# Moving the addition of the two scan directions to GpSimd, the gelu product one step later, and the bf16 copy of the convolution to VectorE

**Profiler page.** How to read it: one execution, slowest core, us unless ns; L and a number is a source line. 1 busy time by engine, 2 the same in 40 slices (tenths; PEclk the granted TensorE clock), 3 DMA queues, 4 the chain that set the end, 5 groups by cost and what they waited for, 6 DMA issues and landing times.

```text
span 1427.4 us, 21377 instructions; the slowest of 8 cores (1421.8 to 1427.4 us)
## 1 busy us (share of the span) xinstructions
PE 1289.6 (90%) x7667; PEld 639.7 (45%) x7667; DVE 555.7 (39%) x932; ACT 548.2 (38%) x720; POOL 119.9 (8%) x229
## 2 busy tenths in 40 slices
PE   3799999956667999999999999998899999999996
PEld 2344444422223434444444444454666544444443
DVE  2411112347887521212333222258555443112234
ACT  3611111369996631111341112154688744111122
POOL 2111100001111100000001111110000010000000
PEclk9899999977777999999999999999899999999998
DMA  8999870217898954641338999950200347452002
GB/s 191 169 172 163 140 117 8 37 30 88 108 144 123 167 112 80 104 85 30 64 57 141 167 149 149 172 86 15 60 2 2 60 67 120 82 105 42 0 16 104
DMA packets 41662, 133.14 MB, mean 93 GB/s; under 512 B 7704, under 2 KB 10960, under 8 KB 41432
## 3 DMA queue, kind: packets, MB, share of 16 engines
q0 software_dynamic: 33168, 119.81, 52.1%
q1 hardware_dynamic: 7664, 11.73, 2.4%
q10 hardware_dynamic: 728, 0.23, 0.1%
HBM read 245.22 MB, written 6.32 MB: 176 GB/s over the span
## 4 chain that ended last, share of the span: by engine, by line
PE 76%; ACT 10%; DVE 7%; issue 5%; ACTq 1%; DMA 1%; DVEq 0%
PE pss L557 40%; PE pss L590 20%; PE pss L910 3%; PE pss L768 3%; PE pss L935 2%; PE pss L866 2%; PE pss L653 2%; ACT s_hT L1052 2%; DVE s_xn L1386 1%; PE pss L474 1%; PE pss L666 1%; ACT s_ra L1158 1%; ACT s_ra L1152 1%; ACT s_tm L1163 1%; ACT s_PT L1239 1%
## 5 line engine op out<-in xcount | busy, mean ns | idle before, releaser
L557 PE MATMUL pss<-s_hT,s_unit 128*128 128x512 bf16 x2816 | 617.3, 381 | 8.3 <-ACT s_hT L1052 5.4
L557 PEld LDWEIGHTS pss<-s_hT,s_unit 128*128 128x128 bf16 x2816 | 274.3, 98 | 339.1 <-issue 15.9
L590 PE MATMUL pss<-s_act,s_unit 128*128 128x512 bf16 x1408 | 308.6, 379 | 0.0
L1471 DVE TENSOR_TENSOR s_act<-s_sg,pss 128x512 bf16<-128x512 f32 x176 | 120.5, 687 | 468.8 <-PE pss L557 436.9
L1099 ACT ACTIVATE s_sg<-pss 128x512 f32<-128x512 f32 x176 | 104.4, 596 | 455.1 <-PE pss L557 455.0
L590 PEld LDWEIGHTS pss<-s_act,s_unit 128*128 128x128 bf16 x1408 | 137.2, 98 | 162.3
L1034 ACT ACTIVATE s_sq<-s_xT 128x512 bf16<-128x512 f32 x104 | 63.8, 628 | 274.9 <-DVE s_xT L1403 266.8
L1403 DVE SCALAR_TENSOR_TENSOR s_xT<-pss,s_coefg,s_xT 128x512 f32<-128x512 f32 x96 | 70.7, 749 | 208.0 <-PE pss L590 184.2
L1239 ACT ACTIVATE s_PT<-pss,s_maskb 128x1024 bf16<-128x1024 f32 x96 | 103.3, 1113 | 27.2 <-PE pss L910 26.3
L1902 POOL DMA_DIRECT2D s_unit<-ffn_w_gu x88 | 46.8, 540 | 520.9 <-PE pss L557 206.5
L653 PE MATMUL pss<-s_hT,s_unit 128*128 128x512 bf16 x256 | 67.9, 431 | 9.0 <-ACT s_hT L1052 7.4
(11 more groups left out here) (164 smaller groups left out, 848.9 us busy)
## 6 DMA issues: line engine op xcount, KB each, us to landing
s_unit<-ffn_w_gu POOLq DMA_DIRECT2D x88, 512.0 KB, 10.0
s_unit<-mod_w POOLq DMA_DIRECT2D x72, 512.0 KB, 12.0
s_unit<-ffn_w_down POOLq DMA_DIRECT2D x32, 704.0 KB, 8.0
s_xtok<-xin SPq DMA_DIRECT2D x8, 512.0 KB, 10.8
s_unit<-lru_w_in POOLq DMA_DIRECT2D x16, 256.0 KB, 6.3
y<-s_ytok SPq DMA_DIRECT2D x8, 512.0 KB, 3.3
s_unit<-att_w_qkv POOLq DMA_DIRECT2D x6, 512.0 KB, 16.2
s_unit<-lru_w_out POOLq DMA_DIRECT2D x4, 512.0 KB, 8.6
```

The source lines that it names most:

```text
L557: mm = PE.matmul(ps[b][:], sv[:, dc, g, :], hT[:, dc, half(tt)], start=(dc == 0), stop=(dc == DC - 1))
L590: mm = PE.matmul(ps[b][:], sv[:, fc, :], act[tt][:, fc, :], start=(fc == 0), stop=(fc == FC - 1))
L1471: DVE.tensor_tensor(out=act[tt][:, j, :], in0=sg[k % 4][:], in1=p[:], op=ALU.mult).then_inc(prod_at[f], 1)
```

**Starting point.**

| what | value |
|---|---|
| time, median of 3 runs | 1428.87 us (1428.07 to 1506.91) |
| the profiled execution, its time / span of its slowest core (core 5) | 1428.42 us / 1427.4 us |
| spans of the 8 cores, granted TensorE clock | 1421.8 to 1427.4 us, 0.952 to 0.958 |
| busy over the span: TensorE, VectorE, ScalarE, GpSimd | 90%, 39%, 38%, 8% |
| chain that ended last, by engine | TensorE 76%, ScalarE 10%, VectorE 7%, issue 5% |
| stretch 352 to 370 us (recurrent block), busy of 18 us: TensorE, VectorE, ScalarE | 14.03, 17.00, 16.44 us |
| stretch 370 to 388 us, the same | 10.38, 14.87, 16.01 us |
| stretch 424 to 442 us, the same; share of the DMA engines' time, rate | 11.39, 17.00, 16.81 us; 1.01, 151 GB/s |

**Computes.**

```python
def rglru_block(xn, w_in, conv_w, conv_b, gate_w, gate_b, lam, w_out, h0):
    xb, yb = jnp.split(xn @ w_in, 2, axis=-1)
    xc = centred_dwconv(xb, conv_w, conv_b)                 # 4 taps
    gl = ...                                                # xc times 64x64 blocks, 2 directions x 2 gates
    r, i = sigmoid(gl + gate_b)
    log_a = LRU_C * r * log_sigmoid(lam)
    a = exp(log_a)
    u = sqrt(-expm1(2.0 * log_a)) * (i * xc)
    hf, hf_last = linear_scan(a[0], u[0], h0[:, 0], False)
    hb, hb_last = linear_scan(a[1], u[1], h0[:, 1], True)
    y = (hf + hb) * gelu(yb)
    return y @ w_out, stack([hf_last, hb_last])
```

**Patch.** The addition of the two directions of chunks 0 to 6 is done by GpSimd, between its weight loads: each addition stands ahead of a certain load and waits for the scans of its chunk. The product with the gelu of these chunks is one VectorE instruction over 1,024 tokens, in the next chunk's step, after the convolution. Chunk 7 keeps both on VectorE. The bf16 copy moves from ScalarE to VectorE, right after the convolution's taps. A semaphore `y_at` counts finished products, and who reused `gy` or `iu` waits for it.

```diff
-        LRU_STEP, CONV_STEP = 9, 6
-        slot_done = {"lru tiles": [(lru_at, LRU_STEP * DC)],
+        LRU_STEP, CONV_STEP = 6, 6
+        slot_done = {"lru tiles": [(lru_at, LRU_STEP * DC), (y_at, 2 * DC)],
...
             def gelu(dc):
...
-                    ACT.wait_ge(lru_at, LRU_STEP * (dc - 3))
+                    ACT.wait_ge(y_at, 2 * (dc - 3))
...
-                ACT.wait_ge(conv_at, CONV_STEP * (dc + 1))
-                if dc >= 2:
-                    _, s_full, n = pair(("gate", (dc - 2) * 4 + 3))
-                    ACT.wait_ge(s_full, n)
-                ACT.activation(out=xcb[k][:], in_=xc[k][:], func=AF.Copy).then_inc(xcb_at, 1)
...
                         if dc >= 2 and d == 0 and gi == 0:
-                            ACT.wait_ge(lru_at, LRU_STEP * (dc - 1))
+                            ACT.wait_ge(y_at, 2 * (dc - 1))
...
+            def as_bf16(dc):
+                DVE.wait_ge(conv_at, CONV_STEP * (dc + 1))
+                if dc >= 2:
+                    b, n = banks.at["gate", (dc - 2) * 4 + 3]
+                    DVE.wait_ge(full[b], n + 1)
+                DVE.tensor_copy(out=xcb[dc % 2][:], in_=xc[dc % 2][:]).then_inc(xcb_at, 1)
...
-                DVE.wait_ge(lru_at, base + 6)
-                DVE.tensor_tensor(out=U[:, 0, :], in0=U[:, 0, :], in1=U[:, 1, :], op=ALU.add).then_inc(lru_at, 1)
-                DVE.wait_ge(lru_at, base + 7)
+
+            def product(dc):
+
+                U, G = iu[dc % 2], gy[dc % 4]
+                DVE.wait_ge(dirs_added, ADDED * (dc + 1))
+                DVE.wait_ge(gy_at, dc + 1)
+                DVE.tensor_tensor(out=yT[:, dc, :], in0=U[:, 0, :], in1=G[:], op=ALU.mult).then_inc(y_at, 2)
...
             conv(0)
+            as_bf16(0)
             for dc in range(DC):
                 if dc + 1 < DC:
                     conv(dc + 1)
+                    as_bf16(dc + 1)
                 dve_mods(MOD_AT_LRU[dc], MOD_AT_LRU[dc + 1])
+                if dc > 0:
+                    product(dc - 1)
                 scans(dc)
+            last_product()
...
+            add_ahead_of = {("wix", 4): 0, ("wix", 5): 1, ("wix", 6): 2, ("wix", 7): 3, ("wig", 6): 4,
+                            ("mod", 38): 5, ("wlo", 0): 6}
             POOL.wait_ge(xtok_in[5], 16)
             for key in loads:
+                if key in add_ahead_of:
+                    dc = add_ahead_of[key]
+                    U = iu[dc % 2]
+                    POOL.wait_ge(lru_at, LRU_STEP * (dc + 1))
+                    POOL.tensor_tensor(out=U[:, 0, :], in0=U[:, 0, :], in1=U[:, 1, :],
+                                       op=ALU.add).then_inc(dirs_added, 1)
                 i, _ = slot_want[key]
```

More of the change, by code:

```diff
@@ L179, in build_program @@
         lru_at = sem("lru_at")
+        dirs_added = sem("dirs_added")
+        last_added = sem("last_added")
+        y_at = sem("y_at")
         sttok_at = sem("sttok_at")
@@ L632, in take_pair @@
             return b, n
+        ADDED = 1
         def pe_lru():
@@ L707, in part @@
                     slot_done[key] = [(full[b], n)]
-            PE.wait_ge(lru_at, LRU_STEP * (DC - 1))
+            PE.wait_ge(y_at, 2 * (DC - 1))
             for do in range(AHEAD):
                 part(0, do, range(DC - 1))
-            PE.wait_ge(lru_at, LRU_STEP * DC - 1)
+            PE.wait_ge(y_at, 2 * DC - 1)
             for do in range(AHEAD):
@@ L717, in pe_lru_out @@
                 pe_sumsq(s + 1, 0, do - AHEAD)
+            PE.wait_ge(lru_at, LRU_STEP * DC)
             for hf in range(2):
@@ L724, in pe_lru_out @@
                 mm.then_inc(full[b], 1)
-            PE.wait_ge(lru_at, LRU_STEP * DC)
+            PE.wait_ge(y_at, 2 * DC)
             for dc in range(2, 6):
@@ L1520, in scans @@
                 k = dc % 2
-                A, U, M, C, G = ra[k], iu[k], tm[k], xc[k], gy[dc % 4]
+                A, U, M, C = ra[k], iu[k], tm[k], xc[k]
                 base = LRU_STEP * dc
@@ L1539, in scans, with last_product @@
                                 in_=by_segment(U, SEG - 1, T - SEG + 1, NSEG)).then_inc(lru_at, 1)
-                DVE.wait_ge(lru_at, base + 6)
-                DVE.tensor_tensor(out=U[:, 0, :], in0=U[:, 0, :], in1=U[:, 1, :], op=ALU.add).then_inc(lru_at, 1)
-                DVE.wait_ge(lru_at, base + 7)
+            def product(dc):
[3 more added lines that the diff above has]
+                DVE.tensor_tensor(out=yT[:, dc, :], in0=U[:, 0, :], in1=G[:], op=ALU.mult).then_inc(y_at, 2)
+            def last_product():
+                dc = DC - 1
+                U, G = iu[dc % 2], gy[dc % 4]
+                DVE.wait_ge(lru_at, LRU_STEP * dc + 6)
+                DVE.tensor_tensor(out=U[:, 0, :], in0=U[:, 0, :], in1=U[:, 1, :], op=ALU.add).then_inc(last_added, 1)
+                DVE.wait_ge(last_added, 1)
                 DVE.wait_ge(gy_at, dc + 1)
@@ L1545, in scans @@
                     DVE.tensor_tensor(out=yT[:, dc, half(tt)], in0=U[:, 0, half(tt)], in1=G[:, half(tt)],
-                                      op=ALU.mult).then_inc(lru_at, 1)
+                                      op=ALU.mult).then_inc(y_at, 1)
             conv(0)
+            as_bf16(0)
             for dc in range(DC):
```

**Predicted.** The prediction took ScalarE and VectorE, in turns, to bound the recurrent block. Seven turns at about 1.3 us give 9 us, less 2.5 us for waiting loads, net 6.5 us: 1422.3 us, range 1415 to 1431 us.

**Effect.** About level: a run takes 0.35% more time than it did.

| | before | after |
|---|---|---|
| time, median of 8 runs each | 1429.08 us | 1433.97 us (1431.22 to 1436.9) |
| ratio of after to before, 95% interval | | 1.0035 [1.0024, 1.0045] |
| profiled execution, time / span of its slowest core | 1428.42 / 1427.4 us (core 5) | 1436.9 / 1435.8 us (core 4) |
| spans of the 8 cores, mean granted TensorE clock | 1421.8 to 1427.4 us, 0.952 to 0.958 | 1415.1 to 1435.8 us, 0.951 to 0.957 |
| recurrent block, mean of the cores (shortest to longest) | 162.5 us (161.8 to 163.1) | 163.8 us (157.7 to 169.1) |

The account below looks back on a forecast made before the run.

Parts of the forecast that it names:

- What limits the block: Recurrent block: ScalarE and VectorE limit in turns; moving the copy takes about 2.2 us per odd-to-even turn, 1.0 us per even-to-odd.
- The gain: Recurrent block: seven turns at about 1.3 us give 9 us, VectorE's own work being 16.3 to 16.9 us a turn.
- The costs: Moved work: copy on VectorE perhaps 0.6 us, at worst 1.2; addition on GpSimd guessed at 2.5 us; SBUF contention nothing.
- 2.5 us given back for loads that wait behind the additions: GpSimd's load queue: chunk 7's modulation loads wait for scans and an addition, landing about when wanted or some us late.
- more mildly: GpSimd's load queue: twice before chunk 7, loads held behind additions were to come late in the same way, but less.
- The way to the other side: Recurrent block: late modulation weights hold VectorE 4 to 5 us three times, copy costs 1.2 us; ends at about 1436 us.

**Why the prediction was wrong.**

The main cause of the 4.9 us is the place of the additions in GpSimd's queue of weight loads. GpSimd issues all weight loads in one fixed order, and an addition that waits for the scans of its chunk lets no load behind it go. The modulation weights for chunks 3, 5 and 7 came late, TensorE waited for them, and VectorE and ScalarE, whose next inputs come from TensorE in order, waited with it: VectorE 5.99, 5.76 and 9.71 us on the slowest core of the profiled execution. With four of the seven additions moved further down the queue, behind the loads that they had kept waiting, and all else the same, the kernel took 1417.9 us: 10.6 us faster than before instead of 4.9 us slower. The holds, that is the waits with loads behind them, cost 15.5 us.

Point by point:

- **What limits the block: ScalarE and VectorE in turns, and the copy sits on ScalarE's path.** Right. The prediction took 2.2 and 1.0 us in turn from ScalarE's path with the copy gone; in the kernel with the four additions moved it lost 2.3 us (the copy of 1.04 us and the wait of 1.29 us) behind an odd chunk's root and 0.8 us behind an even one's (the copy of 1.05 us, with a wait of 1.11 us for one of 0.89 us). With the copy alone moved the kernel gained 5.2 us. With the additions alone moved, holding nothing, it gained nothing (1428.8 us): VectorE then waited 1.8 to 2.8 us a turn for ScalarE. The two parts are worth something together because the first removes the limit behind which the second was hidden.
- **The gain, seven turns at about 1.3 us, 9 us, with 16.3 to 16.9 us of VectorE's own work a turn.** Right in size: with the four additions moved the middle turns took 16.5 to 17.1 us and the gain was 10.6 us. The split over the turns was not even. From the end of one chunk's scans to that of the next, on the slowest core of that kernel against the slowest of before, the seven turns gained 0.3, 0.7, 2.7, 0.8, 2.1, 0.8 and 2.4 us. The first turn gave almost nothing. The last gave 2.4 us for a reason that the prediction does not have: VectorE has no convolution there, and its wait for the root fell from 4.72 to 2.49 us. That the one made up for the other in the sum is luck. With the copy alone moved, the last turn gave most of the gain, 14.4 us for 18.4 us.
- **The costs: copy 0.6 to 1.2 us, addition 2.5 us, nothing for contention.** Right: the copy took 0.69 us, the addition 2.36 us on GpSimd against 1.23 us on VectorE, and the three large instructions of the convolution, which ran beside it, took 4.04 us as before. The Trainium skill, page "GPSIMD Engine Reference", section 3.1, gives 4497 ns and 2293 ns for such an addition over 2,048 elements, a ratio of 1.96; here the trace has 1.92 over 1,024, which agrees. The Trainium skill, page "VectorE: DVE Perf Modes", section "The perf-mode tier table (the rule you actually need)", has a float32 copy in SBUF in a mode of twice the rate of a float32 addition, 1227 ns against 2293 ns for 2,048 elements, a ratio of 1.87. The copy here also turns float32 into bf16, and the trace has 1.23 us against 0.69 us for 1,024 elements, a ratio of 1.78, which is near.
- **2.5 us given back for loads that wait behind the additions: the step that failed.** The mechanism was seen and mis-sized, 2.5 us for what measured 15.5 us. The transfer itself was well estimated: 21 us for six loads, while on the slowest core the loads issued from 435.75 us were in use from TensorE's side by 458.84 us, 23 us. Wrong was what it was compared with. The prediction let the loads for chunk 7 go out at about 428 us and set their arrival against the time at which the old kernel wanted them, 446.8 us, some 19 us later. The faster turns want them sooner: in the kernel after, VectorE wanted their result at 449.8 us, 14.1 us behind the issue, and so it waited 9.71 us. Wrong too was that the same would happen "more mildly" twice before, for the holds of chunks 1 and 3. These waits were 5.99 and 5.76 us and were paid in full. With these two holds taken away and the later ones kept the kernel took 1424.1 us, so the early ones cost 10.0 us and the late ones 5.5 us. A late load also delays the scans and with them the next loads (435.75 us instead of 428 us), but the need for them moves back as well: the wait ahead of chunk 7 was as long without the early holds, 10.40 us on the slowest core.
- **The way to the other side** named late modulation weights, waits of 4 to 5 us three times and 1436 us; measured were, on the slowest core, waits of 6 to 10 us and, for the kernel, 1434.0 us. It should have been the forecast. Its time also lay outside the stated range of 1415 to 1431 us, so that the range could not hold it. Its other part, a copy of 1.2 us, did not come.

The same waits put into GpSimd's queue of the kernel before, with no arithmetic there, cost only 2.5 us (1431.1 us). So the delay of a load has no fixed price. In the slower turns of the old kernel VectorE wanted the weights of chunk 7 later, 18.2 us behind their issue and not 14.1 us, and there were waits of 1.8, 1.6 and 5.8 us in the same three turns, which swallowed the waits of 2.1, 1.7 and 6.1 us for the late weights almost whole. In the faster turns of the change, without the holds, the slowest core still had a wait in the last of these turns only, of 5.0 us.

The traces show that a wait in the queue keeps back the loads behind it: on the slowest core GpSimd stood 12.68 us before the addition of chunk 5, six loads went out within 3.5 us of its end, and in the stretch 424 to 436 us, while it stood, the busy share of the DMA engines was 0.01, against 1.03 in the kernel before. The Trainium skill, page "DMA: Bandwidth & Descriptors", section "Anatomy of one DMA — SWDGE (gpsimd) path", says that a wait on a semaphore (the counter by which one engine waits for another) happens on the issuing sequencer before dispatch, and that the DMA engines themselves do not wait. The trace agrees.

**What to carry to other kernels.**

Before work goes to an engine that also issues loads, go through its queue load by load: what is behind the new wait, when did it go out before, and when will the faster kernel, not the old one, want it. An instruction that waits belongs behind every load that could go out before its input is ready, as long as its own result is not wanted earlier (one product waited 1.17 us here); a change of four places in a list was worth 15.5 us here, more than the 10.6 us that the moved work gains. And where two engines take turns as the limit, the parts of a change need not add up: here the additions alone gave nothing, the copy alone 5.2 us, both 10.6 us. Try the parts apart before judging either.

**What the runs showed of the hardware.**

In the kernel after the cores drew apart, and in each pair of neighbours one fared well and one badly. VectorE's wait ahead of chunk 7, and the length of the recurrent block, in the profiled execution:

| cores | wait, us | block, us |
|---|---|---|
| 0 / 1 | 8.70 / 5.50 | 166.6 / 157.7 |
| 2 / 3 | 9.57 / 5.89 | 167.8 / 159.2 |
| 4 / 5 | 9.71 / 6.45 | 169.1 / 160.8 |
| 6 / 7 | 6.74 / 9.31 | 161.6 / 167.7 |

In each pair the core that fared badly was the one whose burst of loads for chunk 3 went out later by its own clock (356.9 against 355.3 us for cores 4 and 5); it had also begun the block later, by 1.0 to 3.7 us. Before, no core's block was more than 1.3 us longer than another's. The loads of core 4 came 2.6 to 3.3 us apart: that is the spacing of the multiplications on TensorE, each of which waited for its load. The Trainium skill, page "HBM Reference", section "Specifications (TRN2)", says that the two cores of a pair share the bandwidth of one memory, about 716 GB/s. Two bursts at one time, the later one served last, would look like this. But core 4 moved 179 GB/s from 448 to 460 us and core 5 167 GB/s from 438 to 450 us, together under half of that figure, and no run here had one core of a pair alone: the cause of the spread is not shown. It matters as the slowest core sets the time: the mean of the block rose by 1.4 us, the longest by 6.0 us.
